# Another order of the projection stages: transposes, small loads, scores and pooling, evacuations and squares

## The edit

It moves calls, and changes what three loads wait for. The transposes of tiles 2 and 3 go between the first-half products of v, and VectorE copies tile 3. The mask, bias and mixing loads wait for tile 5 instead of a weight half; the loads of the memory rows and what stands behind them on that queue wait for tile 7 and are recorded before the loads of tiles 8 to 11. In the first batch each gelu evacuation is recorded ahead of the squares of a tile. The memory rows are squared later; the scores of the first batch are split around the pooling; in the fourth batch products, projections and transposes change places; and the last half of the sample attention moves one step back in the fill-in table.

```diff
--- before.py
+++ after.py
@@ -842,7 +842,7 @@
         def mem_loads():
-            s.dma("sp", [(gm, gvec[1].partition_broadcast(128))], writes=gm_b, owner=mem_o)
+            s.dma("sp", [(gm, gvec[1].partition_broadcast(128))], writes=gm_b, owner=mem_o, after=[xst_b[3]])
             m32 = kvs[0].bitcast(F32)
@@ -903,15 +903,15 @@
         vpart(0, 0)
+        T(2, "act")
         vpart(1, 0)
-        T(2, "act")
+        T(3)
         vpart(2, 0)
-        T(3, "act")
         vpart(3, 0)
...
         s.dma("sp", [(bnd[:, B_CUR:B_SC], cb[:, B_CUR:B_SC])], writes=[bnd_b], owner=bnd_b)
-        setup_loads([slot_b[1][0]])
+        setup_loads([xst_b[1]])
         for i in range(4):
@@ -929,7 +929,9 @@
             us.append(U(0, g, parts=(1,)))
-            na.append(norm_a([4 + g]))
+            if g:
+                na.append(norm_a([3 + g]))
+        na.append(norm_a([7]))
         setup_ops(0)
@@ -953,12 +955,12 @@
         P(5)
-        load_x(BT[2], queue="pool")
-        load_next("kv")
         mem_loads()
...
         hst = hist_loads()
+        load_x(BT[2], queue="pool")
+        load_next("kv")
         vmm(2)
@@ -981,8 +983,6 @@
         MIX(1, 1, *us[1])
-        mst = norm_a([100, 101])
-        norm_b(*mst)
         N(nx[2])
@@ -990,6 +990,8 @@
         MIX(1, 3, *us[3])
+        mst = norm_a([100, 101])
+        norm_b(*mst)
 
@@ -1019,14 +1021,14 @@
         vfin()
+        T(nx[0], "act")
         S(0, 0)
-        S(0, 1)
         for i in range(4):
...
         WIN(2)
+        S(0, 1)
+        us = [U(2, 0, True)]
         AV(0, 0)
-        T(nx[0])
-        us = [U(2, 0, True)]
         AV(0, 1)
@@ -1050,25 +1052,25 @@
         S(1, 0)
+        P(14)
         Q(3)
...
         norm_b(*n16)
-        P(14)
         P(15)
+        N(16)
         AV(1, 0)
         AV(1, 1)
-        N(16)
         s.dma("sp", [(gb[:], gbv.partition_broadcast(128))], writes=[gb_b], owner=gb_b)
...
         vmm(1)
-        T(16)
+        T(16, "act")
         vmm(2)
+        vmm(3)
         Q(4)
-        vmm(3)
         P(16)
@@ -1158,10 +1160,9 @@
             (2, 2): lambda: (SA3(0), SA3(1)),
-            (0, 3): lambda: (SA1(2), SA1(3)),
-            (1, 3): lambda: (SA2(2), SA2(3)),
-            (2, 3): lambda: (SA2b(2), SA2b(3)),
-            (0, 4): lambda: (SA3(2), SA3(3)),
+            (1, 3): lambda: (SA1(2), SA1(3)),
+            (2, 3): lambda: (SA2(2), SA2(3)),
+            (0, 4): lambda: (SA2b(2), SA2b(3)),
         }
@@ -1179,6 +1180,8 @@
                 G(1, 4)
+                SA3(2)
+                SA3(3)
             B(m, si)
```

## The program it belongs to

```python
h = rmsnorm(x, g_mix)
u, v, p, q, gate_logits = split(h @ w_in)
u = gelu(u); vhat = layernorm(gelu(v), g_v, b_v)
a = (u * (tril(w_s) @ vhat + b_s)) @ w_out_a            # per chunk of 128 positions, 4 groups
b = (pooled(p) @ w_pool * pool_scale) @ w_out_b         # trailing means of 2, 4, 8, 16 rows, minus p
c = memory_attend(q, mem_k, mem_v) @ w_out_c            # 256 memory tokens, 4 heads
g_a, g_b, g_c = split(sigmoid(gate_logits))
x = x + (g_a * a + g_b * b + g_c * c) @ w_o
h2 = rmsnorm(x, g_ffn)
x = x + square(relu(h2 @ w_up)) @ w_down
y = rmsnorm(x, g_final)
# mem_k, mem_v come from rmsnorm(mem) @ w_kv; the sample group has them, and 15 pooling rows, as inputs
```

## Where the time went without the edit

| | before |
|---|---|
| time, median of 3 runs | 944.57 us (944.48 to 945.01) |
| the profiled execution's own time | 943.52 us |
| its span, slowest core (all cores 938.8 to 942.0) | 942.0 us |
| TensorE matmul busy | 909.1 us (97%) |
| VectorE / ScalarE / GpSimd busy | 387.8 / 303.5 / 281.6 us |
| mean granted TensorE clock, all cores | 0.992 to 0.995 |
| chain that ended last | 89% TensorE, 5% DMA, 1% each ScalarE, VectorE and issue |

### Profiler output for the unedited kernel

The page is one execution under the profiler, slowest core; times in us unless marked ns, Lnnn a source line. Parts: engine busy times, 40 slices in busy tenths (PEclk is TensorE's granted clock), DMA queues, the critical chain, the costliest instruction groups (busy, mean ns, idle before and its releaser), DMA issues.

```text
span 942.0 us, 15396 instructions; the slowest of 8 cores (938.8 to 942.0 us)
## 1 busy us (share of the span) xinstructions
PE 909.1 (97%) x5187; PEld 464.5 (49%) x5187; DVE 387.8 (41%) x642; ACT 303.5 (32%) x532; POOL 281.6 (30%) x289
## 2 busy tenths in 40 slices
PE   6899989999999999999999999999999999999995
PEld 2555545444555555544455444554445544455442
DVE  3667755224322222247532343223432244322576
ACT  3346755874222222223333001330013300133232
POOL 3243316233433333334333101331013310133243
PEclk9989999999999999999999999999999999999998
DMA  8973468105672210278640503105031050310134
GB/s 181 237 187 96 91 113 139 48 6 85 189 126 46 46 31 16 45 216 153 102 79 1 90 1 59 32 1 90 1 57 34 1 90 1 60 31 1 68 148 165
DMA packets 34634, 74.39 MB, mean 79 GB/s; under 512 B 19950, under 2 KB 20973, under 8 KB 31102
## 3 DMA queue, kind: packets, MB, share of 16 engines
q0 software_dynamic: 7344, 40.90, 24.3%
q1 hardware_dynamic: 27068, 32.48, 12.0%
q10 hardware_dynamic: 146, 0.04, 0.0%
HBM read 94.49 MB, written 10.22 MB: 111 GB/s over the span
## 4 chain that ended last, share of the span: by engine, by line
PE 89%; DMA 5%; ACT 1%; issue 1%; DVE 1%; POOL 0%; DVEq 0%; SPq 0%; POOLq 0%; ACTq 0%
PE bank L352 88%; DMA X<-bsx 2%; DMA slot<-wpk 2%; DMA CR<-ck 1%; PE bank L355 1%; ACT L358 1%; ACT X L358 0%; DVE X L370 0%; DVE hT L376 0%; DVEq L128 0%; ACT fA L358 0%; ACT CR L358 0%; POOL stats L361 0%; DVE stats L589 0%; POOL X L159 0%
## 5 line engine op out<-in xcount | busy, mean ns | idle before, releaser
L352 PE MATMUL bank<-hT,slot 128*128 128x436 bf16 (+3 forms) x2480 | 466.5, 347 | 4.2 <-DVE hT L376 2.0
L352 PEld LDWEIGHTS bank<-hT,slot 128*128 128x128 bf16 x2480 | 239.0, 98 | 217.7 <-issue 8.3
L352 PE MATMUL bank<-slot,CR 128*128 128x512 bf16 (+1 forms) x1376 | 296.3, 378 | 0.0
L358 ACT ACTIVATE fA<-bank 128x436 f32<-128x436 f32 (+2 forms) x215 | 115.6, 545 | 340.0 <-PE bank L352 319.6
L352 PEld LDWEIGHTS bank<-slot,CR 128*128 128x128 bf16 x1376 | 134.6, 98 | 160.5
L370 DVE SCALAR_TENSOR_TENSOR X<-bank,stats,X 128x512 f32<-128x512 f32 x136 | 102.0, 750 | 119.8 <-PE bank L352 119.8
L358 ACT ACTIVATE fW<-bank 128x436 f32<-128x436 f32 (+2 forms) x103 | 54.8, 535 | 164.1 <-PE bank L352 162.4
L361 POOL TENSOR_TENSOR CR<-fA 128x436 bf16<-128x436 f32 (+1 forms) x69 | 67.5, 980 | 108.9 <-ACT fA L358 105.0
L361 DVE TENSOR_TENSOR CR<-fA 128x436 bf16<-128x436 f32 (+1 forms) x51 | 32.8, 646 | 116.8 <-ACT fA L358 116.8
L361 DVE TENSOR_TENSOR fA<-bank,fA 128x436 f32<-128x436 f32 (+1 forms) x77 | 42.9, 605 | 78.6 <-PE bank L352 75.2
L361 POOL TENSOR_TENSOR stats<-stats,nhalf 128x1 f32<-128x1 f32 (+3 forms) x34 | 37.7, 1110 | 107.0 <-DVE stats L367 65.6
(11 more groups left out here) (95 smaller groups left out, 475.0 us busy)
## 6 DMA issues: line engine op xcount, KB each, us to landing
slot<-wpk POOLq DMA_DIRECT2D x27, 1024.0 KB, 12.3
X<-x SPq DMA_DIRECT2D x24, 512.0 KB, 9.8
y<-hT SPq DMA_DIRECT2D x17, 512.0 KB, 2.7
X<-x POOLq DMA_DIRECT2D x10, 512.0 KB, 9.5
slot<-wpk POOLq DMA_DIRECT2D x6, 512.0 KB, 18.1
CR<-ck POOLq DMA_DIRECT2D x4, 512.0 KB, 10.0
CR<-cv POOLq DMA_DIRECT2D x4, 512.0 KB, 12.4
CR<-mem SPq DMA_DIRECT2D x2, 512.0 KB, 24.5
```

The lines of the kernel that those rows point to most:

```text
L352: s.op("pe", lambda e: e.matmul(out, lhsT=lhsT, rhs=rhs, start=start, stop=stop), R_, W_)
L358: s.op("act", lambda e: e.activation(out=out, in_=in_, func=func, **kw), R_, W_)
```

## Timing with the edit

The kernel needs nearly the same time, 0.44% less.

The changed kernel takes 940.88 us, the median of 5 runs (940.19 to 941.34), against 945.01 us for the kernel before, measured beside it: a ratio of 0.9956, interval 0.9942 to 0.9969. It is faster by 4.1 us (2.9 to 5.5), about half of the 8 us forecast. (The 944.57 us given above for the kernel before is the median of three of its five runs.)

A forecast was written before the change was run, and what follows sets the result against it. TensorE, 97% busy, was taken to bound the kernel. Gains of 2.4, 2.8, 3.6 and 2.0 us make 10.8; less 2.8 for new waits leaves 8 us: 936.5 us, range 931 to 942.

The forecast's parts named there:

- transposes put between the first products: Opening: transposes of tiles 2 and 3 between first-half products shrink the 2.9 us waits on ScalarE's hT copies by 2.4.
- the hole between 42 and 48 us: TensorE's 3.1 and 1.3 us waits, put down to late tiles 6, 7 and bias row, shrink by 2.8 us.
- clock behind that hole: Granted clock of 0.87 and 0.79 in two 10 us stretches after the waits at 42 to 48 us: 2.0 us back.
- the later waits: Waits on normalised rows (2.7 us), VectorE's hT copies (2.0) and the exponentials (1.4) lose about 3.6 us together.
- 2.8 us for new ones: Deduction of 2.8 us for new waits made by reordering the queues of VectorE and ScalarE.
- The prediction's way to a slower kernel: Bias row, loaded after tile 5, needs about 20 us; first mixing waits some 5 us more: 947 us, chance of slower 0.06.
- the 3.4 us of lost work: Work lost to the low granted clock in two 10 us stretches after 42 to 48 us; 2.0 us expected back.

## Afterwards

### Why the prediction was right in direction and wrong in size

The forecast was 8 us, from TensorE's waits in the trace of the kernel before: 2.4 us from transposes put between the first products, 2.8 us from the hole between 42 and 48 us, 2.0 us of clock behind that hole, 3.6 us from the later waits, less 2.8 us for new ones. Measured were 4.1 us (945.01 to 940.88; ratio 0.9956, 0.9942 to 0.9969).

**The step that failed is the hole, and with it the clock behind it: 4.8 us of the forecast.** The hole was put down to two row tiles and a bias row whose loads land late; none of them held it up by more than 0.1 us, and it grew. The other terms came out near their sizes: 2.3 us made in the opening, 3.25 us in the later waits, and 2.2 us of new waits in the opening (mean of the cores). Less 0.5 us lost behind the hole they make 2.9 us, and the two profiled executions differ by 3.0 (943.52 and 940.52 us); where the medians of the runs get 4.1, no trace shows.

**The main cause of the gain is the fourth batch.** The reordering of tiles 12 to 16 alone, on the kernel before, took 941.38 us (0.9965, 0.9950 to 0.9979); the whole change without it took 943.84 us (0.9989, 0.9972 to 1.0005), no measurable difference. The two add up to the whole. In the trace, three waits of TensorE for VectorE (0.77, 0.92 and 1.27 us) vanish, and the stretch from the projection of tile 12 to that batch's pooling falls from 24.9 to 21.7 us. These three waits belonged to the 3.6 us of the later waits, and that term was right in sum (3.25 us of it here), in part by luck: it was credited to the later memory norm and the interleaved scores, and the fourth batch's products and transposes were not named. Those two, in the third batch, gave nothing: from the second pooling to the projection of tile 12 it takes 48.0 us before and 48.1 after. A wait of 1.4 us on a scaled row went, and one of 1.2 us on ScalarE's copy of a transposed tile came right behind it; the scores lost 1.4 us in one place and got 1.2 us in two.

**The hole had another cause than the loads.** In the kernel before, TensorE idles 4.3 us in it on each of the eight cores: 1.3 us before the transposes of tile 4 and 3.1 before those of tile 5. VectorE's timeline there, on the slowest core (start, us, operation, idle before and its releaser), reads:

```profile
42.55 0.15 DVE L367 TENSOR_SCALAR stats<-stats 128x1 f32<-128x1 f32 x1 [1.37 <-ACT X L358]
42.72 1.28 DVE L370 SCALAR_TENSOR_TENSOR X<-X,stats,gb 128x1024 bf16<-128x1024 f32 x1
43.92 0.68 DVE L361 TENSOR_TENSOR CC<-bank,X 128x512 f32<-128x512 f32 x1
...
45.98 2.03 DVE L370 SCALAR_TENSOR_TENSOR X<-X,stats,gb 128x1024 bf16<-128x1024 f32 x1
47.94 0.14 DVE L367 TENSOR_SCALAR stats<-stats 128x1 f32<-128x1 f32 x1
```

The first scaling, of tile 4, waits for ScalarE's squares. The constant of the mixing, CC, which reads the bias row, follows it without idle time: the row had landed at 43.3 us, 0.6 us before, and on six other cores 2.8 to 5.8 us before; on the eighth, where it landed at 43.9 us, it held CC back by 0.1 us. The statistic of tile 6 behind the scaling of tile 5 did not wait either, although on this core ScalarE had waited 2.1 us for that tile's load. So earlier loads could not shorten the hole by more than 0.1 us. What sets it is work in order on ScalarE and VectorE: 3.44 us from ScalarE's first gelu (the evacuation of a u product) to the scaling of tile 4, and 5.55 us from there to tile 5's transposes (5.64 on one core). After the change TensorE idles 4.6 to 7.1 us there (median 5.4). No run shortened this work itself, so what that would give is not shown.

**The 2.4 us of the opening were right in place and lost on the way.** TensorE starts the p products 2.3 us earlier (medians of the cores). It reaches tile 5 only 0.07 us earlier, because the change makes new waits there, for which the forecast had taken off 2.8 us without naming a place. VectorE's timeline after the change, on the slowest core, reads:

```profile
39.70 0.69 DVE L361 TENSOR_TENSOR fW<-fW,cstt 128x512 f32<-128x512 f32 x1 [4.86 <-DMA fW<-wst]
...
42.02 1.28 DVE L370 SCALAR_TENSOR_TENSOR X<-X,stats,gb 128x1024 bf16<-128x1024 f32 x1
45.40 0.69 DVE L361 TENSOR_TENSOR CC<-bank,X 128x512 f32<-128x512 f32 x1 [2.09 <-DMA X<-bsx]
46.20 0.75 DVE L370 SCALAR_TENSOR_TENSOR fA<-bank,cstt,CC 128x512 f32<-128x512 f32 x1
46.87 0.68 DVE L376 COPY hT<-bank 128x1024 bf16<-128x1024 bf16 x1
47.46 2.03 DVE L370 SCALAR_TENSOR_TENSOR X<-X,stats,gb 128x1024 bf16<-128x1024 f32 x1
```

Tile 4 is scaled, then the constant CC, the first mixing and the copy of tile 4 follow, then the scaling of tile 5, which TensorE waits for. The lead was spent at three places:

- about 0.5 us (median; 0 to 1.4) in front of the first pooling, where TensorE now meets the load of the bands (products of p to first pooling: 3.57 us before, 4.10 after);
- 0.86 us on ScalarE. With the gelus ahead of the squares, the first scaling follows the first gelu by 4.30 us on most cores; with the old order by 3.44, on all cores of the kernel before and on most where it was put back. TensorE did not wait for the evacuations here: its u products, 6.9 to 7.1 us, run without a wait between them before and after. The squares were in the path;
- 0.8 us on VectorE in the mean of the cores, and on some cores only. It stands 2.6 to 5.9 us for the mixing weights on all cores, since these loads now start at about 36 us instead of 21, but the squares are not ready earlier either: the first scaling comes later than those 4.30 us on two cores alone, by 0.5 and 0.9 us. On three cores VectorE waits again at CC, 0.7 to 2.1 us, on the slowest one for the bias row. From the first scaling to tile 5 these three take 6.3 to 7.7 us, the other five 5.5 as before.

The prediction's way to a slower kernel, a bias row released late that costs some 5 us, came true in part: it took 8.6 us from its issue and not 20, and it cost the mixing a wait of 2.1 us on one core. (The loads held back are the mixing weights and two bias rows; the mask comes with the constants, whose release did not change.) The places vary from one execution to another: with everything but the fourth batch reordered, the opening is the same and tile 5 comes at 48.55 us again, but no core waits at CC, and the bands hold TensorE for 1.6 us (median).

Four more kernels, variants of the changed one, show how these places hang together: the mixing and bias loads released by the weight half again (loads early), the squares recorded in the old order (squares early), both, and both with the bands released half a weight load earlier.

| median of the cores, us | before | after | loads early | squares early | both early | both, and bands |
|---|---|---|---|---|---|---|
| tile 4 is scaled on VectorE | 43.1 | 42.2 | 42.7 | 41.9 | 41.5 | 41.4 |
| tile 5 is transposed | 48.7 | 48.6 | 48.3 | 48.0 | 47.1 | 47.0 |
| time of the kernel | 945.0 | 940.9 | 941.4 | 940.3 | 940.0 | 939.0 |

Undoing the late loads alone (941.35 us) left tile 4 waiting for the squares; undoing the late squares alone (940.29 us) left the bias row late; with both undone the next load in line, the bands, held the slowest core for 3.3 us (939.95 us); with that too earlier, the time was 939.03 us (0.9935, 0.9912 to 0.9957). Several arrivals meet at one point, and the last one counts. In the last two kernels the hole is back at the 4.3 us that it had before (medians), so the lead passes it whole. The steps of the last row are each within the noise of the times, and the first products start between 15.4 and 16.6 us (medians) in these runs, so only the whole row and the waits in the traces carry this, and which of loads and squares costs more isn't settled.

**The 2.0 us of clock had the wrong sign.** They hung on a shorter hole. On the slowest core TensorE's wait before tile 5's transposes grew from 3.1 to 5.2 us, and the clock was lower on most cores; mean granted clock of 40 to 60 us, core by core:

| core | 0 | 1 | 2 | 3 | 4 | 5 | 6 | 7 |
|---|---|---|---|---|---|---|---|---|
| before | 0.91 | 0.91 | 0.91 | 0.91 | 0.91 | 0.91 | 0.91 | 0.83 |
| after | 0.74 | 0.83 | 0.83 | 0.91 | 0.83 | 0.83 | 0.74 | 0.83 |

The two cores at 0.74 are those that idle longest in the hole (6.5 and 7.1 us). Idle time does not settle it alone: core 3 idles 5.8 us and stands at 0.91, and before the change all eight idle 4.3 to 4.4. That is a second slip: the 3.4 us of lost work were read on the slowest core, the only one at 0.83; the others had half of it to give back (0.09 of 20 us, 1.8 us). Of the clock's cost after the change the runs show a bound, not a price: 0.08 of 20 us is 1.6 us if TensorE were busy throughout; from tile 5 to the second pooling the medians lose 0.5 us.

On the slowest core after the change, the 10 us with 2.9 us of matmuls have a granted clock of 0.75, that of 1.2 GHz for half of the time; the next 10 us, with 9.7 us of matmuls, still have 0.74, and from 60 us on it is 1.00 again. The Trainium skill, "TensorE: Matmul & The Clock Gate", section "What's actually happening", says that the default state is throttled and that activity releases the throttle; the trace agrees, in that the clock fell in the stretch with little work and rose again in the full one.

### What to carry to other kernels

Before a wait of the busiest engine is credited to a change, follow what ends it back on its own engine, and look at every core. A load that lands shortly before is not the cause when the instruction that reads it follows the one ahead of it without idle time: here the bias row landed 0.6 us before its reader started on the core that was profiled slowest, and 2.8 to 5.8 us before on six others, and the hole was set by squares, scalings and copies. The slowest core of the profile may also be the only one that shows a price, as with the clock here. Putting evacuations ahead of other work, or loads behind it, pays only where somebody waits for them; here TensorE did not wait for the evacuations, while the squares and the small loads were what the next batch waited for.

### What the runs showed of the hardware that was not expected

The same scaling on VectorE (128 x 1024, fp32 to bf16) takes 1.28 us, and 2.03 us where GpSimd's multiplication of the mixing has started just before it, in the kernel before, after the change and in every run here:

```profile
47.16 1.26 POOL L361 TENSOR_TENSOR X<-fA 128x512 bf16<-128x512 f32 x1 [3.44 <-DVE fA L370]
...
50.42 2.35 POOL L361 TENSOR_TENSOR X<-fA 128x512 bf16<-128x512 f32 x1 [0.17 <-DVE fA L370]
```

That is GpSimd's timeline on the slowest core after the change: its first multiplication starts 0.30 us before the long scaling and takes 1.26 us; the second starts 0.06 us behind the next scaling (50.36, 1.28 us) and takes 2.35. In both pairs the one that starts later is the one that is lengthened. The Trainium skill, "SBUF — State Buffer", section "Who interferes with whom", says that a VectorE instruction with two SBUF inputs contends with a GpSimd instruction that reads SBUF, and that issue order decides which of them waits; both rows agree.

The same small load took 20 us or 8, depending on when it was issued: the mixing weights and the bias row (256 KB each) took 20.1 us (median of two loads) and 20.2 us from issue to landing on the slowest core of the kernel before, issued from 22 us on among the loads of weights and tiles, and 7.9 and 8.6 us after the change, issued from 36 us on; the bands (176 KB), which were not moved, took 12.6 and 12.7 us. So the 20 us of a row's load were no property of that row. Which of the transfers beside it made the difference is not shown.
